# Forgetting-attention kernel: query tiles of the two heads of a pair taken in turn, pairs of light tiles next to pairs of heavy ones

## The chip, the core and the metric

One core of a Trainium2 chip. The metric is the device time of one launch in microseconds (us). The kernel before took 2128.99 us as the median of three runs.

## What is computed

One transformer block on 1024 tokens of width 1024, in float32: a gated feed-forward (SwiGLU), a mixer, a second feed-forward, each behind a modulated RMS norm. Half of the mixer is attention with 8 heads of width 64, the other half a gated linear recurrence (HGRN2) with 4 heads. The change lies in the attention:

```python
for blk in range(S // Q_BLOCK):            # 8 blocks of 128 queries
    q0 = blk * Q_BLOCK
    L = q0 + Q_BLOCK
    s = einsum('bhqd,bhkd->bhqk', q[:, :, q0:L], k[:, :, :L]) * scale
    s = s + F[:, :, q0:L, None] - F[:, :, None, :L]      # F: running sum of the log forget gates
    s = where(kpos <= qpos, s, -inf)
    p = softmax(s, axis=-1)
    outs.append(einsum('bhqk,bhkd->bhqd', p, v[:, :, :L]))
```

Query tile j sees j + 1 blocks of 128 keys, so tile 7 is eight times as much work as tile 0.

## The kernel before

The program is written engine by engine: PE (TensorE), ACT (ScalarE), DVE (VectorE), POOL (GpSimd) and SP (the DMA queue) each have their own list of instructions, carried out in order, and meet through semaphores. The order of the work is written out by hand. PE works on large float32 products in three passes (high and low parts, lines 727 to 729), and these fill most of the time.

The mixer runs in four rounds. Round i does `attention(i)`, the two heads of one pair (rows 0 to 63 and 64 to 127 of the tiles), and then `hgrn(i)`, one head of the recurrence. Round 0's attention stands alone; rounds 1 and 2 and the attention of round 3 come from a hardware loop. `attention` has 18 steps, n = 0 to 17; the table `Q_TILE` says which query tile step n takes, and in the kernel before the head is `n // TT` (TT = 8): steps 0 to 7 are head 0, steps 8 to 15 head 1.

In step n each engine does, in this order:

- PE (line 958): `scores` of tile n into PSUM area 2 (lines 924 to 927; it waits until the exponential of tile n-1 has read that area); then `triples`, pieces of the products of the recurrence's inputs, used as filling, by the table `fill` (three in most steps, two in steps 1 and 15, four in step 17); at odd n from 3 on `pv`, the product with V of the pair of tiles n-3 and n-2 (lines 954, 955; it waits for the low part of tile n-2's transposed probabilities); then `turn_probs`, the transposes of tile n-1 into PSUM area 1 (line 938; they wait for the scaled probabilities n-1 and the low part of tile n-2).
- ACT (line 1422): `exp_tile` n (line 1407), `pT_hi_tile` n-1 (line 1415, rounds the transposes to the high part), and by step number other work: copies of the filling's products, high parts of weights, in step 8 two sigmoids (1448, 1449), in step 10 a logarithm (1452). The function tables of sigmoid and logarithm are not those of the exponential, so a table load stands before and after.
- DVE (line 2032): `row_max` n (1981), by step number `round_lo` (low parts of weights, steps 2, 7, 13), `out_group` (2004, 2006: takes the output of a pair of tiles out of PSUM) and `gate_step` (gate arithmetic and scans, steps 9, 11, 13, 14, 15), then `scale_probs` n (1987, 1989) and `pT_lo_tile` n-1 (1996).

Two tiles 2g and 2g+1 form a pair: one `pv(g)` multiplies both by the same V, so they have to be of one head and neighbours. The score area, the transposes' area and the probabilities of a pair are what the steps hand on to each other.

Of the kernel before, what the change touches and what calls it, by code (L numbers as in the profile page):

```python
# [35 lines left out]
def build(nc, x, c, w_ada, b_ada, g_norm1, ffn1_w_in, ffn1_w_out, g_norm_mix, w_in_mix, b_fgate,  # L36
# [4 lines left out]
    TT = S // P  # L41
# [46 lines left out]
    with ctx:  # L88
# [63 lines left out]
        v_st = ov("v_st", [P, TT, 2, 2, HD], F32R, 16)  # L152
# [331 lines left out]
        ATTN_TURN = 4  # L484
        T_ALL = 4 * KH + 1

        Q_TILE = [*range(TT), 6, 7, 4, 5, 2, 3, 0, 1]

        def qk_tiles(a, n):
            return (stage, qk_f) if n == 0 else (k_stage, k_f)  # L490
# [233 lines left out]
        def _(pe):  # L724
# [184 lines left out]

            def scores(i, n):  # L910

                e, j = n // TT, Q_TILE[n]
                qt = slice(j * P, (j + 1) * P)
                L = (j + 1) * P
                if n == 0:
                    pe.wait_ge(a_lo, 2 * i + 2)
                    pe.wait_ge(aug_loaded, 64 * (i + 1))
                    pe.wait_ge(g_oc, i)
                else:
                    pe.wait_ge(t_exp, 2 * TT * i + n)  # L920
                for hb in range((L + BANK - 1) // BANK):
                    c0, c1 = hb * BANK, min(L, (hb + 1) * BANK)
                    dst = ps[:, 2, hb, 0:c1 - c0]
                    pe.matmul(dst, q_st[e][:, qt], k_st[e][:, c0:c1], start=True, stop=False)  # L924
                    if c1 == L:
                        pe.matmul(ps[:, 2, hb, L - P - c0:L - c0], ident_bf[:, :], causal_bf[:, :], start=False, stop=False)
                    last = pe.matmul(dst, q_aug[e][0:KA, qt], k_aug[e][0:KA, c0:c1], start=False, stop=True)  # L927
                last.then_inc(t_S, 1)

            def turn_probs(i, n):  # L930
                j = Q_TILE[n]
                pe.wait_ge(t_P, 2 * TT * i + n + 1)
                if n == 0:
                    pe.wait_ge(a_vlo, i + 1)
                else:
                    pe.wait_ge(t_lo, 2 * TT * i + n)
                for kb in range(j + 1):
                    last = pe.transpose(ps[:, 1, kb // 4, (kb % 4) * P:(kb % 4 + 1) * P],  # L938
                                        probs[:, n % 2, kb * P:(kb + 1) * P], ident[:, :])
                last.then_inc(t_T, 1)  # L940

            def pv(i, g):
                jg = Q_TILE[2 * g]
                if g == 0:
                    pe.wait_ge(a_vlo, i + 1)
                    pe.wait_ge(g_mixed, i)
                pe.wait_ge(t_lo, 2 * TT * i + 2 * g + 2)
                if g >= 2:
                    pe.wait_ge(t_O, 2 * (TT * i + g - 1))
                for kb in range(jg + 2):  # L950
                    c0 = P if kb == jg + 1 else 0
                    v_both = v_st[:, kb, g // (TT // 2)].rearrange("p s k -> p (s k)")
                    dst = ps[:, 3, g % 2, c0:2 * P]
                    pe.matmul(dst, v_both, pT_hi[:, kb, c0:2 * P], start=kb == 0, stop=False)
                    last = pe.matmul(dst, v_both, pT_lo[:, kb, c0:2 * P], start=False, stop=kb == jg + 1)  # L955
                last.then_inc(t_PV, 1)

            def attention(i, pending):


                n0 = 4 + PER_I * i
                free = [lambda hf: pe.wait_ge(a_g, 2 * i + 2),
                        lambda hf: pe.wait_ge(m_copied, 2 + 10 * i + 1 + hf),
                        lambda hf: pe.wait_ge(m_copied, 2 + 10 * i + 3 + hf),
                        lambda hf: pe.wait_ge(m_copied, 2 + 10 * i + 5 + hf)]
                fill = [0, 3] + [5 + 3 * n for n in range(6)] + [23 + 3*n for n in range(8)] + [46, 49, 48 + I_BESIDE]
                for n in range(2 * TT + 2):
                    if n < 2 * TT:
                        scores(i, n)

                    for t in range(fill[n], fill[n + 1]):
                        unit = t // 16
                        triples(n0 + unit, unit % 2, 0, t % 16, t % 16 + 1, free[unit])
                    if n == 0 and pending:
                        turn_back(hgrn_rms, dec[:, 1], i)
                    if n >= 3 and n % 2 == 1:
                        pv(i, (n - 3) // 2)
                    if 1 <= n <= 2 * TT:
                        turn_probs(i, n - 1)
# [218 lines left out]
        def _(act):  # L1198
# [202 lines left out]
            def exp_tile(i, n):  # L1401
                j = Q_TILE[n]
                L = (j + 1) * P
                act.wait_ge(t_max, 2 * TT * i + n + 1)
                if n >= 2:
                    act.wait_ge(t_T, 2 * TT * i + n - 1)
                act.activation(probs[:, n % 2, 0:L], pair(2)[:, 0:L], ACT.Exp, bias=neg_max[:, n % 2:n % 2 + 1],  # L1407
                               accum_out=row_sum[:, n % 2:n % 2 + 1]).then_inc(t_exp, 1)

            def pT_hi_tile(i, n):  # L1410
                j = Q_TILE[n]
                act.wait_ge(t_T, 2 * TT * i + n + 1)
                if n and n % 2 == 0:
                    act.wait_ge(t_PV, TT * i + n // 2)
                act.activation(pT_hi[:, 0:j + 1, (n % 2) * P:(n % 2 + 1) * P],  # L1415
                               pair(1)[:, 0:(j + 1) * P].rearrange("p (t k) -> p t k", k=P), ACT.Copy).then_inc(t_hi, 1)
# [264 lines left out]
        def _(dve):  # L1681
# [296 lines left out]
            def row_max(i, n):  # L1978
                L = (Q_TILE[n] + 1) * P
                dve.wait_ge(t_S, 2 * TT * i + n + 1)  # L1980
                dve.tensor_reduce(neg_max[:, n % 2:n % 2 + 1], pair(2)[:, 0:L], AX_X, ALU.max, negate=True
                                  ).then_inc(t_max, 1)
# [14 lines left out]
                                  half(pT_hi).bitcast(F32), ALU.subtract).then_inc(t_lo, 1)  # L1997

            def out_group(i, g):
                e, jg = g // (TT // 2), Q_TILE[2 * g]  # L2000
                r = slice(HD * e, HD * e + HD)
                dve.wait_ge(t_PV, TT * i + g + 1)
                dst = mixed[r, i, jg * P:(jg + 2) * P]
                dve.tensor_copy(dst, ps[HD:P, 3, g % 2, 0:2 * P]).then_inc(t_O, 1)
                dve.wait_ge(t_O, 2 * (TT * i + g) + 1)
                dve.tensor_tensor(dst, ps[0:HD, 3, g % 2, 0:2 * P], dst, ALU.add).then_inc(t_O, 1)
# [25 lines left out]
            def attention(i, pending):  # L2032
                for n in range(2 * TT + 2):
                    if n < 2 * TT:
                        row_max(i, n)
                        if n == 1 and pending:
                            mix_hgrn_out(i)
                        if n in (2, 7, 13):
                            round_lo(i, {2: 1, 7: 2, 13: 3}[n])
                        if n >= 4 and n % 2 == 0:  # L2040
                            out_group(i, n // 2 - 2)
                        gate_step(i, n)
                        scale_probs(i, n)
                    if 1 <= n <= 2 * TT:
                        pT_lo_tile(i, n - 1)
                    if n == 0 and pending:
                        rms_inverse(hgrn_rms, i)
                    if n >= 2 * TT:
                        out_group(i, n - 10)
                    if n == 2 * TT:  # L2050
                        dve.wait_ge(g_e, 3 * i + 1)
                        dve.tensor_tensor(kd_cols[:, :], kd_cols[:, :], kk[:, :], ALU.mult).then_inc(g_kdT, 1)
# [331 lines left out]
```

## Time and profile before

| | |
|---|---|
| median of three runs | 2128.99 us (2126.09 to 2130.57) |
| the profiled execution, its own time | 2125.9 us |
| its span | 2124.2 us |
| mean granted clock of PE | 0.98 |
| PE busy | 2049.8 us, 97% |
| PE weight loads busy | 1714.4 us, 81% |
| DVE busy | 1371.2 us, 65% |
| ACT busy | 850.4 us, 40% |

A busy share is an average over the whole launch. The attention parts of the four rounds lie at about 795 to 865, 938 to 1011, 1085 to 1156 and 1228 to 1300 us from the start of the span. The times in the timelines below are from the span's start too, so that the distance between the starts of two neighbouring matmuls is the time that the first one really took of PE.

### The profile page before, as it was taken

What the parts mean: (1) busy time and instruction counts of PE and PEld (TensorE: products, weight loads), DVE (VectorE), ACT (ScalarE), POOL (GpSimd) and SP (SyncE); (2) the same over time, 40 slices, a digit from 0 to 9 for tenths busy, and PEclk for the clock granted to TensorE, in tenths of its full rate; (3) what the DMA queues carried; (4) which work ended last, traced back from release to release, by engine and by line L of the source; (5) the groups of instructions that cost most, each with busy time, mean ns of one, the idle gap of its engine ahead of it and who ended that gap; (6) DMA issues with size and microseconds to landing.
All of it is one profiled execution on the core that took longest, in us unless ns stands there. A gap on an engine that the chain in (4) does not pass through costs nothing.

```text
span 2124.2 us, 27727 instructions
## 1 busy us (share of the span) xinstructions
PE 2049.8 (97%) x9921; PEld 1714.4 (81%) x9921; DVE 1371.2 (65%) x1935; ACT 850.4 (40%) x1219; POOL 123.3 (6%) x211
## 2 busy tenths in 40 slices
PE   4999999999999999999999999999999999999998
PEld 4888888887888877888887878787888888888787
DVE  6977787764565566667577578648766666633334
ACT  5433333232243365456456466324333333322322
POOL 6000000001200000000000000000000000001000
PEclk7999999999999999999999999999999999999999
DMA  9344544338754420110101011232332233254443
GB/s 365 93 141 117 148 138 128 100 99 296 248 188 147 130 66 21 32 30 21 32 22 31 20 31 59 81 99 89 90 89 75 73 89 89 81 211 148 155 154 121
DMA packets 181917, 230.86 MB, mean 109 GB/s; under 512 B 7508, under 2 KB 137676, under 8 KB 180812
## 3 DMA queue, kind: packets, MB, share of 16 engines
q1 hardware_dynamic: 155300, 132.72, 20.8%
q0 software_dynamic: 23424, 84.16, 12.0%
q10 hardware_dynamic: 3112, 12.86, 1.7%
q8 instruction: 57, 0.93, 0.2%
q14 instruction: 24, 0.20, 0.0%
HBM read 189.59 MB, written 40.11 MB: 108 GB/s over the span
## 4 chain that ended last, share of the span: by engine, by line
PE 84%; DVE 5%; ACT 5%; DMA 3%; issue 2%; SPq 0%; POOL 0%; ACTq 0%; DVEq 0%
PE ps L727 25%; PE ps L729 25%; PE ps L728 25%; DMA ada_late<-in_w_ada_dram 1%; PE ps L992 1%; PE ps L938 1%; DMA ada_second<-in_w_ada_dram 1%; PE ps L742 1%; ACT probs L1407 1%; PE ps L924 1%; PE ps L927 1%; PE ps L735 1%; DMA x_rows<-in_x_dram 1%; PE ps L955 1%; ACT pT_hi L1415 1%
## 5 line engine op out<-in xcount | busy, mean ns | idle before, releaser
L727 PE MATMUL ps<-h_hi,w_hi 128*128 128x512 f32 x720 | 292.4, 406 | 12.3 <-DVE h_lo L1739 4.5
L729 PE MATMUL ps<-h_hi,w_lo 128*128 128x512 f32 x720 | 286.4, 398 | 0.0
L728 PE MATMUL ps<-h_lo,w_hi 128*128 128x512 f32 x720 | 285.8, 397 | 0.0
L727 PE MATMUL ps<-da_hi,dw_hi 128*128 128x512 f32 x704 | 277.6, 394 | 4.9 <-DVE dw_lo L1843 4.9
L729 PE MATMUL ps<-da_hi,dw_lo 128*128 128x512 f32 x704 | 275.9, 392 | 0.0
L728 PE MATMUL ps<-da_lo,dw_hi 128*128 128x512 f32 x704 | 275.7, 392 | 0.0
L727 PE MATMUL ps<-T_hi,op_hi 128*128 128x512 f32 x640 | 249.4, 390 | 0.0
L729 PE MATMUL ps<-T_hi,op_lo 128*128 128x512 f32 x640 | 249.0, 389 | 0.0
L728 PE MATMUL ps<-T_lo,op_hi 128*128 128x512 f32 x640 | 249.0, 389 | 0.0
L1214 ACT ACTIVATE op_hi<-S_f 128x512 fp32r<-128x512 f32 x160 | 100.9, 633 | 309.5 <-PE ps L729 299.3
L1840 DVE TENSOR_TENSOR da_lo<-act_raw,da_hi 128x512 fp32r<-128x512 f32 x88 | 60.9, 692 | 214.8 <-ACT da_hi L1263 214.8
L727 PE MATMUL ps<-h_hi,op_hi 128*128 128x512 f32 x480 | 186.8, 389 | 0.0
L728 PE MATMUL ps<-h_lo,op_hi 128*128 128x512 f32 x480 | 186.7, 389 | 0.0
L729 PE MATMUL ps<-h_hi,op_lo 128*128 128x512 f32 x480 | 186.7, 389 | 0.0
L1263 ACT ACTIVATE da_hi<-act_raw 128x512 fp32r<-128x512 f32 x88 | 55.5, 631 | 296.5 <-PE ps L729 284.4
L727 PEld LDWEIGHTS ps<-h_hi,w_hi 128*128 128x128 f32 x720 | 138.9, 193 | 39.6 <-issue 8.7
L729 PEld LDWEIGHTS ps<-h_hi,w_lo 128*128 128x128 f32 x720 | 138.0, 192 | 30.7
L727 PEld LDWEIGHTS ps<-da_hi,dw_hi 128*128 128x128 f32 x704 | 133.3, 189 | 34.1 <-DVE dw_lo L1843 6.2
L728 PEld LDWEIGHTS ps<-h_lo,w_hi 128*128 128x128 f32 x720 | 138.4, 192 | 25.9
L729 PEld LDWEIGHTS ps<-da_hi,dw_lo 128*128 128x128 f32 x704 | 133.3, 189 | 28.1
L728 PEld LDWEIGHTS ps<-da_lo,dw_hi 128*128 128x128 f32 x704 | 133.5, 190 | 27.4
L1854 DVE TENSOR_TENSOR c<-ps,u 128x512 f32<-128x512 f32 x120 | 82.9, 691 | 109.3 <-PE ps L729 109.0
(286 smaller groups left out, 3519.2 us busy)
## 6 DMA issues: line engine op xcount, KB each, us to landing
w_raw<-in_ffn_w_out_dram POOLq DMA_DIRECT2D x84, 512.0 KB, 3.7
raw<-in_ffn_w_in_dram SPq DMA_DIRECT2D x44, 512.0 KB, 5.4
raw_odd<-in_ffn_w_in_dram SPq DMA_DIRECT2D x44, 512.0 KB, 5.8
act_rows<-act_out SPq DMA_DIRECT2D x44, 512.0 KB, 3.5
act_raw<-act_rows SPq DMA_DIRECT2D x88, 256.0 KB, 2.6
ada_ring<-in_w_ada_dram POOLq DMA_DIRECT2D x32, 512.0 KB, 3.8
raw<-in_w_in_mix_dram SPq DMA_DIRECT2D x29, 512.0 KB, 4.0
ada_late<-in_w_ada_dram POOLq DMA_DIRECT2D x24, 512.0 KB, 4.9
```

The costliest lines, as they stand in the source:

```text
L727: pe.matmul(dst, whi, mhi, start=start, stop=False)
L728: pe.matmul(dst, whi, mlo, start=False, stop=False)
L729: return pe.matmul(dst, wlo, mhi, start=False, stop=stop)
L735: last = pe.matmul(bank(bk)[:, c0 + d:c0 + d + 1], ada_sum(v)[:, d * P:(d + 1) * P], ones[:, 0:1], start=True, stop=True)
L742: last = pe.matmul(pair(r.p_)[:, t * r.blocks:(t + 1) * r.blocks], squares[:, t * P:(t + 1) * P], block_ones[:, 0:P:HD] if r.blocks == 2 e ...
L924: pe.matmul(dst, q_st[e][:, qt], k_st[e][:, c0:c1], start=True, stop=False)
L927: last = pe.matmul(dst, q_aug[e][0:KA, qt], k_aug[e][0:KA, c0:c1], start=False, stop=True)
L938: last = pe.transpose(ps[:, 1, kb // 4, (kb % 4) * P:(kb % 4 + 1) * P], probs[:, n % 2, kb * P:(kb + 1) * P], ident[:, :])
L1214: act.activation(op_hi[j][:, :, :], operand_source(j, q), ACT.Copy).then_inc(s_hi, 1)
L1263: act.activation(da_hi[slot][:, :], act_raw[:, parity], ACT.Copy).then_inc(s_dhi, 1)
L1840: dve.tensor_tensor(da_lo[slot][:, :], act_raw[:, parity], da_hi[slot][:, :].bitcast(F32), ALU.subtract).then_inc(s_dlo, 1)
L1854: dve.tensor_tensor(dst, bank(bk), other, ALU.add).then_inc(s_read, 1)
```

## The change

The order of tiles becomes 0, 1 of head 0, then 6, 7 of head 1, 2, 3 of head 0, 4, 5 of head 1, and after that 4, 5 of head 0, 2, 3 of head 1, 6, 7 of head 0 and 0, 1 of head 1. The head comes from a table `HEAD`, where it was computed from the step before. Which instructions there are, on every engine, stays the same in kind, count and sizes.

```diff
--- before.py
+++ after.py
@@ -484,7 +484,8 @@
         ATTN_TURN = 4
         T_ALL = 4 * KH + 1
 
-        Q_TILE = [*range(TT), 6, 7, 4, 5, 2, 3, 0, 1]
+        Q_TILE = [0, 1, 6, 7, 2, 3, 4, 5, 4, 5, 2, 3, 6, 7, 0, 1]
+        HEAD = [n // 2 % 2 for n in range(2 * TT)]
 
         def qk_tiles(a, n):
             return (stage, qk_f) if n == 0 else (k_stage, k_f)
@@ -909,7 +910,7 @@
 
             def scores(i, n):
 
-                e, j = n // TT, Q_TILE[n]
+                e, j = HEAD[n], Q_TILE[n]
                 qt = slice(j * P, (j + 1) * P)
                 L = (j + 1) * P
                 if n == 0:
@@ -949,7 +950,7 @@
                     pe.wait_ge(t_O, 2 * (TT * i + g - 1))
                 for kb in range(jg + 2):
                     c0 = P if kb == jg + 1 else 0
-                    v_both = v_st[:, kb, g // (TT // 2)].rearrange("p s k -> p (s k)")
+                    v_both = v_st[:, kb, HEAD[2 * g]].rearrange("p s k -> p (s k)")
                     dst = ps[:, 3, g % 2, c0:2 * P]
                     pe.matmul(dst, v_both, pT_hi[:, kb, c0:2 * P], start=kb == 0, stop=False)
                     last = pe.matmul(dst, v_both, pT_lo[:, kb, c0:2 * P], start=False, stop=kb == jg + 1)
@@ -1997,7 +1998,7 @@
                                   half(pT_hi).bitcast(F32), ALU.subtract).then_inc(t_lo, 1)
 
             def out_group(i, g):
-                e, jg = g // (TT // 2), Q_TILE[2 * g]
+                e, jg = HEAD[2 * g], Q_TILE[2 * g]
                 r = slice(HD * e, HD * e + HD)
                 dve.wait_ge(t_PV, TT * i + g + 1)
                 dst = mixed[r, i, jg * P:(jg + 2) * P]
```

How it moves the instructions is shown at two places of round 0. The first is ACT in steps 7 to 9, around the two sigmoids. `probs` are the exponentials, `pT_hi` the high part of the transposed probabilities, `f_cols` and `kk` the gates. Before:

```order
L1415 ACTIVATE pT_hi<-ps 128x7x128
L1407 ACTIVATE probs,row_sum<-ps,neg_max 128x896
L1415 ACTIVATE pT_hi<-ps 128x8x128
L1448 ACT_TABLE_LOAD
L1448 ACTIVATE f_cols<-z_b 128x1024
L1449 ACTIVATE kk<-z_b 128x1024
L1407 ACT_TABLE_LOAD
L1407 ACTIVATE probs,row_sum<-ps,neg_max 128x1024
L1415 ACTIVATE pT_hi<-ps 128x7x128
```

With the change (all lines of the file are one higher):

```order
L1416 ACTIVATE pT_hi<-ps 128x5x128
L1408 ACTIVATE probs,row_sum<-ps,neg_max 128x640
L1416 ACTIVATE pT_hi<-ps 128x6x128
L1449 ACT_TABLE_LOAD
L1449 ACTIVATE f_cols<-z_b 128x1024
L1450 ACTIVATE kk<-z_b 128x1024
L1408 ACT_TABLE_LOAD
L1408 ACTIVATE probs,row_sum<-ps,neg_max 128x768
L1416 ACTIVATE pT_hi<-ps 128x5x128
```

The table loads and the sigmoids stand where they stood; the exponentials and the high parts beside them shrink from 7 and 8 blocks of keys to 5 and 6.

The second is DVE in step 14 and the beginning of step 15: `neg_max` is the row maximum of a tile, `mixed` the output of a pair, `z_b` a scan, `pT_lo` the low part of tile 13's transposed probabilities, for which PE's product with V in step 15 waits. Before:

```order
L1981 TENSOR_REDUCE neg_max<-ps 128x1
L2004 COPY mixed<-ps 64x256
L2006 TENSOR_TENSOR mixed<-ps,mixed 64x256
L2023 SCALAR_TENSOR_TENSOR z_b<-ones,f_cols 128x128 x2
L1987 RECIPROCAL row_inv<-row_sum 128x1
L1989 TENSOR_SCALAR probs<-probs,row_inv 128x128
L1996 TENSOR_TENSOR pT_lo<-ps,pT_hi 128x4x128
L1981 TENSOR_REDUCE neg_max<-ps 128x1
L2029 TENSOR_TENSOR kd_cols<-z_b 128x1024
```

With the change:

```order
L1982 TENSOR_REDUCE neg_max<-ps 128x1
L2005 COPY mixed<-ps 64x256
L2007 TENSOR_TENSOR mixed<-ps,mixed 64x256
L2024 SCALAR_TENSOR_TENSOR z_b<-ones,f_cols 128x128 x2
L1988 RECIPROCAL row_inv<-row_sum 128x1
L1990 TENSOR_SCALAR probs<-probs,row_inv 128x128
L1997 TENSOR_TENSOR pT_lo<-ps,pT_hi 128x8x128
L1982 TENSOR_REDUCE neg_max<-ps 128x1
L2030 TENSOR_TENSOR kd_cols<-z_b 128x1024
```

The low part of tile 13 grows from 4 to 8 blocks; all else here keeps its place and size.

## Rows read from the trace of the kernel before

**Rows 1.** The page, busy time, share of the span and instructions of PE.

```profile
PE 2049.8 (97%) x9921; PEld 1714.4 (81%) x9921; DVE 1371.2 (65%) x1935; ACT 850.4 (40%) x1219; POOL 123.3 (6%) x211
```

**Rows 2.** Source line 924 (scores), PE alone: idle time before it (us, times) until.

```profile
  ACT probs L1407: 7.5, 15
```

**Rows 3.** PE's timeline in round 1: start, length, operation, [idle before, releaser].

```profile
963.75 0.50 PE L924 MATMUL ps<-k_st,q_st 128*128 128x512 f32 x1 [0.18 <-ACT probs L1407]
...
966.97 0.28 PE L954 MATMUL ps<-pT_hi,v_st 128*128 128x256 f32 x1
...
968.33 0.95 PE L938 MATMUL ps<-ident,probs 128*128 128x128 f32 x7
969.04 0.48 PE L924 MATMUL ps<-k_st,q_st 128*128 128x512 f32 x1
...
970.08 0.40 PE L727 MATMUL ps<-h_hi,w_hi 128*128 128x512 f32 x1
...
972.16 1.03 PE L938 MATMUL ps<-ident,probs 128*128 128x128 f32 x8
973.62 0.50 PE L924 MATMUL ps<-k_st,q_st 128*128 128x512 f32 x1 [0.43 <-ACT probs L1407]
...
980.38 0.50 PE L924 MATMUL ps<-k_st,q_st 128*128 128x512 f32 x1 [0.74 <-ACT probs L1407]
...
984.12 0.47 PE L924 MATMUL ps<-k_st,q_st 128*128 128x512 f32 x1
...
990.25 0.44 PE L924 MATMUL ps<-k_st,q_st 128*128 128x384 f32 x1 [0.59 <-ACT probs L1407]
...
1000.66 0.36 PE L924 MATMUL ps<-k_st,q_st 128*128 128x256 f32 x1
...
1002.51 0.28 PE L954 MATMUL ps<-pT_hi,v_st 128*128 128x256 f32 x1
```

**Rows 4.** ACT's timeline in the same stretch, same columns.

```profile
947.32 0.58 ACT L1407 ACTIVATE probs<-ps,neg_max 128x384 f32<-128x384 f32 x1 [0.95 <-DVE neg_max L1981]
...
963.60 0.81 ACT L1415 ACTIVATE pT_hi<-ps 128x768 fp32r<-128x768 f32 x1
...
972.47 1.01 ACT L1407 ACTIVATE probs<-ps,neg_max 128x896 f32<-128x896 f32 x1 [2.16 <-DVE neg_max L1981]
...
973.47 1.02 ACT L1415 ACTIVATE pT_hi<-ps 128x1024 fp32r<-128x1024 f32 x1
974.51 1.28 ACT L1448 ACT_TABLE_LOAD   x1
...
979.12 1.11 ACT L1407 ACTIVATE probs<-ps,neg_max 128x1024 f32<-128x1024 f32 x1
...
984.40 1.02 ACT L1415 ACTIVATE pT_hi<-ps 128x1024 fp32r<-128x1024 f32 x1 [0.44 <-PE ps L938]
...
989.21 0.90 ACT L1407 ACTIVATE probs<-ps,neg_max 128x768 f32<-128x768 f32 x1
```

**Rows 5.** DVE's timeline in the same stretch.

```profile
946.74 0.55 DVE L1981 TENSOR_REDUCE neg_max<-ps 128x1 f32<-128x384 f32 x1
...
970.35 1.09 DVE L1996 TENSOR_TENSOR pT_lo<-ps,pT_hi 128x896 fp32r<-128x896 f32 x1 [1.52 <-ACT pT_hi L1415]
971.36 1.08 DVE L1981 TENSOR_REDUCE neg_max<-ps 128x1 f32<-128x896 f32 x1
...
974.52 1.22 DVE L1996 TENSOR_TENSOR pT_lo<-ps,pT_hi 128x1024 fp32r<-128x1024 f32 x1
```

**Rows 6.** PE's timeline, first matmul after the attentions of rounds 1 and 2.

```profile
1011.17 0.47 PE L727 MATMUL ps<-h_hi,w_hi 128*128 128x512 f32 x1 [2.02 <-issue]
...
1156.51 0.47 PE L727 MATMUL ps<-h_hi,w_hi 128*128 128x512 f32 x1 [1.87 <-issue]
```

**Rows 7.** Windows: length, then busy (x) of PE, PEld, DVE, ACT, POOL; PEclk, DMA.

```profile
1013.00:1015.00 2.00, 2.00 (x7) 1.50 (x6) 2.00 (x3) 2.00 (x3) 0.07 (x1) 0.50 0.08 17
1156.00:1158.00 2.00, 1.49 (x7) 1.26 (x8) 2.00 (x2) 1.25 (x2) 2.00 (x4) 1.00 0.06 16
```

## The prediction

> **What bounds the kernel now.** I read the page first: TensorE (PE) is busy 97% of the span [rows 1], so a change costs time only where it lengthens PE's own work or makes PE wait. This one neither adds nor removes a matmul: each head still takes tiles 0 to 7 once per round, and in each of the four rounds the same scores, transposes and products are issued. So the whole effect is in the waits of PE inside `attention`. I read those next, from the view of the score matmul's line: over all four rounds PE stood idle before it for ACT's exponential 15 times, 7.5 us in all [rows 2]. The modelled end of a matmul lies later than the moment at which the next may start: the seven transposes at 968.33 last to 969.28, yet the next score starts at 969.04 [rows 3]. A stall thus costs its idle time plus 0.24, and the 15 cost 7.5 + 3.6 = 11.1 us, about 2.8 a round. Third, the PE timeline of round 1 (rounds 0 to 3) shows where: the scores of steps 7, 9, 10 and 12, at 963.75, 973.62, 980.38 and 990.25 [rows 3]; the two later rounds stall at the same four steps, the first at three of them.
>
> I call "step n" score tile n with what PE does up to the next score: three triples of filler matmuls (2.08 us, 970.08 to 972.16), at odd n the product with V of the pair before, and the transposes of tile n-1. A tile of "b blocks" is query tile b-1. Two times run side by side from one score to the next.
>
> **Cover** is PE's work. From the starts in [rows 3]: a score of 7 blocks 1.04; one of 2 blocks 0.47 (1.85 from 1000.66 to 1002.51, less two triples of 0.69), so 0.11 a block; transposes 0.10 a block (0.71 for 7); a product 1.36 for 6 blocks, the last of half width, so 0.25 a block.
>
> **Chain** is what score n+1 waits for: transposes n-2, pT_hi n-2 (ACT), pT_lo n-2 (VectorE, DVE), then row maximum n, exponential n. From [rows 4, 5]: for 7 blocks the exponential takes 1.01 and the maximum 1.08; for 3 blocks 0.58 and 0.55; pT_hi 0.81 for 6 and 1.02 for 8; pT_lo 1.09 for 7 and 1.22 for 8. Per block that is 0.11 + 0.13 + 0.105 + 0.13. The hand-overs add about 0.5. Check on step 8 before (7 blocks, after 7): 0.5 + 0.92 + 1.01 + 1.08 + 1.01 = 4.5, and 969.04 to 973.62 is 4.58 (pT_lo counts 1.01, since the maximum starts that much after it).
>
> The row to keep in mind: a block more in both tiles lengthens the chain by 0.48 and the cover by 0.21 in an even step and 0.46 in an odd one. The V product in an odd step is of the pair before. Today that pair is about as large as the tile in hand; after the change a light step often has a heavy product and the reverse.
>
> **The change, step by step** (blocks after it: 1 2 | 7 8 | 3 4 | 5 6 | 5 6 | 3 4 | 7 8 | 1 2; before: 1 to 8, then 7 8 | 5 6 | 3 4 | 1 2).
>
> *Scores 7 and 9.* Before they cost 0.18 + 0.24 = 0.42 and 0.43 + 0.24 = 0.67 [rows 3], 1.09 a round. Afterwards steps 6 and 8 both hold 5 blocks. Step 6 has chain 3.1 (pT of 3 blocks) and cover 0.80 + 2.08 + 0.40 = 3.3: no wait. Step 8 has 0.5 + 0.70 + 0.75 + 0.82 + 0.80 = 3.57 against 0.80 + 2.08 + 0.60 = 3.5: 0.1 to 0.2. New ones: score 3, behind a 7-block tile after tile 1. Score, maximum and exponential in line are 1.04 + 0.2 + 1.08 + 1.01 + 0.2 = 3.5 against 1.04 + 2.08 + 0.2 = 3.3: 0.2. Score 5: the pT of a 7-block tile stand before a 3-block one, 0.5 + 0.92 + 1.01 + 0.55 + 0.58 = 3.56 against 0.58 + 2.08 + 0.8 = 3.4: 0.15. Together 0.5 after, so **-0.6**.
>
> *Score 10: the sigmoid.* In step 8 ACT has, behind exponential 8 and pT_hi 7, a table load, two sigmoids and a table load, so that exponential 9 starts at 979.12 [rows 4]. From score 9 to score 10 it is 6.76, of which 0.74 + 0.24 = 0.98 is stall, so the cover is 5.78. The code fixes the place of the sigmoid (step 8), and the tiles around it shrink from 8 to 6 blocks. The cover loses two blocks each in score, V product and transposes, 2 x (0.11 + 0.25 + 0.10) = 0.92. The chain loses two blocks in pT_hi and exponential, 0.42. That adds 0.5 of stall. And pT_hi 7 now starts 0.15 before score 9, because both wait for exponential 8; once that wait is nearly gone, its transposes decide, as they do for pT_hi 9 (984.40, 0.28 after the score at 984.12): some 0.25 later against the score. So **+0.75**.
>
> *Score 12: the logarithm.* The same pattern in step 10, whose tiles shrink too: 6.13 from 984.12 to 990.25, 0.59 + 0.24 = 0.83 of it stall. Cover 5.30 - 0.92 = 4.38; chain 6.13 - 0.42 = 5.71. Stall 1.33: **+0.5**.
>
> *V product of step 15.* Step 15 has two triples, not three, and a score of 2 blocks: 1.85 from its start to the product at 1002.51. That product waits for pT_lo 13. Tile 13 has 4 blocks before and 8 after, and the chain from the score's start is 0.28 + 1.02 + 0.03 + 1.22 + 0.04 = 2.6 (before about 1.6, no wait): **+0.75**, a wait that the trace of before does not have.
>
> *At nothing:* DVE's side work (w_lo, gate arithmetic, scans) keeps its steps. In step 13 it now stands beside the 8-block tile and pushes pT_lo 12 back, for which transposes 13 wait; the cover is score 14, its triples and the slack of step 13, and if that is short it costs 0.1. Nothing moves on the DMA queues: SP's and POOL's waits in a round are on its ends, which keep their counts.
>
> Sum of a round: -0.6 + 0.75 + 0.5 + 0.75 = +1.4 to +1.5, **+6 us** over four. The lower bound takes the new waits at two thirds and the removed ones in full, 0.67 x 2.5 - 1.09 = +0.6 (2.4 in all). The upper takes score 10 at +1.0, score 12 at +0.7, the product at +0.9 and -0.3 for the rest, +2.3 (9.2). The profiled execution took 2125.9, with the sum 2131.9; the median of the runs shown lies 3.1 higher, and I put the sum on that: 2129.0 + 6 = 2135.
>
> **PE's clock.** After the gap of 2.02 before 1011.17 the granted clock stood at 0.50, the level of 1.2 GHz, in the window 1013 to 1015; after the gap of 1.87 before 1156.51 it stayed at 1.00 [rows 6, 7]. The new stalls reach 1.7 and lie shortly one after the other, so I keep a rival for it. [...] The fall after 2.02 of idleness, with PE busy before it, is why the rival keeps a chance.
>
> **Rivals.**
> *No change (2129 to 2132, 0.18).* The +0.75 at the product and the 0.25 of start relation are read from no wait in the trace. Without both, a round has -0.6 + 0.5 + 0.5 = +0.4, 1.6 in all. For it: the small waits depend on tenths. Against it: scores 10 and 12 follow straight from durations.
> *Faster (2124.6, 0.06).* The place is ACT in steps 8 and 10: if the table loads start earlier than I have it, as the tiles before are smaller, the stalls at 10 and 12 stay at 0.98 and 0.83 and only the 1.09 at scores 7 and 9 goes, 4.4 over four rounds. It decides if the sigmoid can start 0.7 earlier against the score; the maximum of tile 8 and transposes 7 stand in the way. The Trainium skill (Perfetto Trace Analysis, Optimization Strategy) recommends interleaving regimes in which different engines are contended. That rule speaks for this change, and by it light beside heavy would gain; the rows agree only for scores 7 and 9.
> *Slower still, by the clock (2139 to 2143, 0.10).* A spell at half clock, some 3 us long like the one at 1011, costs about 1.5; three to five of them on top of the sum give 4 to 8 more.
> *That it does not do what it says* is excluded by the order of the instructions.
>
> **The numbers.** Forecast 2135 (0.66), no change 0.18, the clock 0.10, faster 0.06. About 0.2%, 4.3 us, is what a measurement of this kernel can tell from no change. The forecast's own spread, +2.4 to +9.2, lies partly below that; I give an eighth of its chance, 0.08, to it. So slower is 0.58 + 0.10 = 0.68, same 0.18 + 0.08 = 0.26, faster 0.06. The range takes the no-change case and half of the clock's: 2129.5 to 2141.
>
> **What would show it.** Right: scores 7 and 9 nearly without idle time, score 10 with 1.3 to 1.6 and score 12 with about 1.1 idle, a new wait of a half to 0.9 at the V product before 1003 for pT_lo, small waits at scores 3 and 5; total idle before the score line about 13. Wrong: stalls at 10 and 12 as before, or no wait at that product; or half-clock windows inside `attention` that were not there.

## The result and the profile after

The changed kernel takes 2133.99 us (median of 11 runs, 2128.72 to 2135.28), the kernel before 2127.95 (11 runs, 2122.69 to 2132.99). The ratio is 1.0024, 95% interval 1.0015 to 1.0033: 5.1 us slower, between 3.2 and 7.0 (the ratio is that of the means; the medians lie 6.0 apart). The profiled execution took 2128.72 us, its span is 2126.9.

The page, its span and its busy times:

```profile
span 2126.9 us, 27727 instructions
...
PE 2050.2 (96%) x9921; PEld 1713.2 (81%) x9921; DVE 1372.0 (65%) x1935; ACT 850.8 (40%) x1219; POOL 123.1 (6%) x211
```

PE carries out the same 9921 matmuls as before [rows 1], with 2050.2 us of busy time against 2049.8: no work was added, and what is lost is waiting. The view of the score's line (924 before, 925 now), PE alone:

```profile
  ACT probs L1408: 10.4, 8
```

and of the V product's line:

```profile
  DVE pT_lo L1997: 2.8, 4
```

Against 7.5 us in 15 waits [rows 2] it is 10.4 in 8, two a round, and 2.8 in four new ones: 13.2 in all. (The forecast had about 13 before the score line alone; the small waits that it counted there show no idle time.) The timeline of PE in round 1 shows where they stand:

```profile
939.62 0.36 PE L925 MATMUL ps<-k_st,q_st 128*128 128x256 f32 x1
941.47 0.48 PE L925 MATMUL ps<-k_st,q_st 128*128 128x512 f32 x1
...
944.98 0.50 PE L925 MATMUL ps<-k_st,q_st 128*128 128x512 f32 x1
...
949.31 0.42 PE L925 MATMUL ps<-k_st,q_st 128*128 128x384 f32 x1
...
952.94 0.51 PE L925 MATMUL ps<-k_st,q_st 128*128 128x512 f32 x1
...
965.45 0.47 PE L925 MATMUL ps<-k_st,q_st 128*128 128x512 f32 x1
...
969.07 0.50 PE L925 MATMUL ps<-k_st,q_st 128*128 128x512 f32 x1
...
975.69 0.44 PE L925 MATMUL ps<-k_st,q_st 128*128 128x384 f32 x1 [1.54 <-ACT probs L1408]
978.89 0.47 PE L925 MATMUL ps<-k_st,q_st 128*128 128x512 f32 x1
...
984.60 0.50 PE L925 MATMUL ps<-k_st,q_st 128*128 128x512 f32 x1 [1.06 <-ACT probs L1408]
...
992.97 0.31 PE L925 MATMUL ps<-k_st,q_st 128*128 128x128 f32 x1
...
996.35 0.36 PE L925 MATMUL ps<-k_st,q_st 128*128 128x256 f32 x1
...
999.04 0.39 PE L955 MATMUL ps<-pT_hi,v_st 128*128 128x256 f32 x1 [0.69 <-DVE pT_lo L1997]
...
1006.49 0.28 PE L956 MATMUL ps<-pT_lo,v_st 128*128 128x128 f32 x1
1008.45 0.47 PE L728 MATMUL ps<-h_hi,w_hi 128*128 128x512 f32 x1 [1.69 <-issue]
```

These are the scores of steps 1 to 5, 8 to 12, 14 and 15, the V product of step 15, and the last matmul of the last V product. Against [rows 3]: the idle time before score 9 is gone, before score 10 it has grown from 0.74 to 1.54, before score 12 from 0.59 to 1.06, and the V product waits 0.69. ACT's timeline around the sigmoids, beside [rows 4]:

```profile
969.20 0.81 ACT L1416 ACTIVATE pT_hi<-ps 128x768 fp32r<-128x768 f32 x1 [0.18 <-PE ps L939]
970.03 1.28 ACT L1449 ACT_TABLE_LOAD   x1
...
974.65 0.90 ACT L1408 ACTIVATE probs<-ps,neg_max 128x768 f32<-128x768 f32 x1
```

The time from the table load to the exponential is the same 4.6 us as before, whatever tiles stand beside it. And pT_hi 7 now waits for its transposes and starts 0.13 after score 9 (969.07), where it started 0.15 before. DVE's low part of tile 13, with 8 blocks, ends at 998.92, just before the product that waited for it:

```profile
997.69 1.23 DVE L1997 TENSOR_TENSOR pT_lo<-ps,pT_hi 128x1024 fp32r<-128x1024 f32 x1
```

**One length for all runs.** In what follows the *length* of an attention runs from the score of step 1 to the last matmul of the last V product. It leaves out step 0, which in several rounds stands at half clock. It is 1006.49 - 939.62 = 66.87 here; in the kernel before, round 1, it is 64.91:

```profile
943.96 0.36 PE L924 MATMUL ps<-k_st,q_st 128*128 128x256 f32 x1
...
1008.87 0.28 PE L955 MATMUL ps<-pT_lo,v_st 128*128 128x128 f32 x1
```

| length, us | round 0 | round 1 | round 2 | round 3 |
|---|---|---|---|---|
| before | 65.10 | 64.91 | 64.90 | 64.86 |
| changed | 66.61 | 66.87 | 66.86 | 66.85 |
| more | 1.51 | 1.96 | 1.96 | 1.99 |

Together +7.4 us. Round 0 says less than the others because its step 1 still stood partly at half clock in the kernel before (2.19 us, against 1.78 now); from score 2 on it loses 1.92, which makes 7.8 for the four. The timed difference is 5.1, and the spans of the two profiled executions differ by 2.7 only. In rounds 1 and 2 the hardware loop jumps back behind the attention, and the gap there, 2.02 and 1.87 before [rows 6], is 1.69 and 1.42 now. That need not be an effect of the change: in the profiled execution of experiment 1's second kernel, which has the same waits, the gaps are 2.94 and 1.76. The larger part is PE's clock, for which the last part of the experiments corrects.

### The profile page after: what moved, and what is told of

The parts are those of the page before. It is cut to its first block, busy times and chain, and to the rows that moved or that the text cites. A ratio compares the mean times of both kernels' runs of the same rounds, so it can differ in the third digit from the quotient of the medians.

```text
span 2126.9 us, 27727 instructions
## 1 busy us (share of the span) xinstructions
PE 2050.2 (96%) x9921; PEld 1713.2 (81%) x9921; DVE 1372.0 (65%) x1935; ACT 850.8 (40%) x1219; POOL 123.1 (6%) x211
## 4 chain that ended last, share of the span: by engine, by line
PE 85%; DVE 5%; ACT 4%; DMA 3%; issue 2%; SPq 0%; POOL 0%; ACTq 0%; DVEq 0%
PE ps L728 25%; PE ps L729 25%; PE ps L730 25%; PE ps L993 1%; DMA ada_late<-in_w_ada_dram 1%; PE ps L939 1%; PE ps L925 1%; PE ps L928 1%; DMA ada_second<-in_w_ada_dram 1%; PE ps L743 1%; PE ps L956 1%; PE ps L955 1%; PE ps L736 1%; DMA x_rows<-in_x_dram 1%; DVE A L2122 0%
```

## The experiments

Rounds 1 to 3 of an execution agree within 0.1 us, while the total moves by several microseconds between runs of the same kernel. So the lengths carry the argument, and the totals stand beside them. Lengths are of round 1; the idle times at the score and at the V product are sums over the four rounds.

**1. Heads alone, tiles alone.** The table of tiles of before with the alternating heads, and the reverse:

```diff
-        Q_TILE = [0, 1, 6, 7, 2, 3, 4, 5, 4, 5, 2, 3, 6, 7, 0, 1]
+        Q_TILE = [*range(TT), 6, 7, 4, 5, 2, 3, 0, 1]
```

> Heads in turn, but the tiles in the order of before (0 to 7, then 6 7 4 5 2 3 0 1). Theory (only the sizes of neighbouring tiles count): every instruction has the size it had, so no difference: within 0.2% of before, stalls of PE at scores 7, 9, 10 and 12 as before (0.18, 0.43, 0.74, 0.59 idle), no wait at the V product of step 15. Rival (alternating heads costs something of its own, 5 us of it): about +5 us.

```diff
-        HEAD = [n // 2 % 2 for n in range(2 * TT)]
+        HEAD = [n // TT for n in range(2 * TT)]
```

> The new order of tiles (0 1 6 7 2 3 4 5, 4 5 2 3 6 7 0 1) with the heads as before. Theory: all of the change, +5 to +6 us; idle 1.5 before score 10, 1.1 before score 12, 0.7 before the V product of step 15. Rival (the heads): no difference to before.

Heads alone: length 64.95, total ratio 0.9995 (0.9981 to 1.0008), and the score's line

```profile
  ACT probs L1408: 7.4, 15
```

Tiles alone: length 66.86, ratio 1.0039 (1.0022 to 1.0056), 10.3 us in 8 waits at the score and 2.8 in 4 at the product. So taking the heads in turn costs nothing that can be seen, and the order of the sizes is all of it.

**2. One half of the order at a time**, heads as before:

```diff
-        Q_TILE = [*range(TT), 6, 7, 4, 5, 2, 3, 0, 1]
+        Q_TILE = [0, 1, 6, 7, 2, 3, 4, 5, 6, 7, 4, 5, 2, 3, 0, 1]
```

> The new order in steps 0 to 7 only (0 1 6 7 2 3 4 5), steps 8 to 15 and heads as before. Theory: the first half moves the small waits (score 7 goes, scores 3 and 5 come) and lightens the V product of step 9, from tiles 6 and 7 to 4 and 5: idle before score 10 rises from 0.74 to about 1.1. In sum +0.1 to +0.5 a round, 0 to +2 us, no difference that can be told. Rival (the heavy pair at steps 2 and 3, beside the start of a round, is what costs): +4 us or more, with a large wait at score 3 or 4.

```diff
-        Q_TILE = [*range(TT), 6, 7, 4, 5, 2, 3, 0, 1]
+        Q_TILE = [*range(TT), 4, 5, 2, 3, 6, 7, 0, 1]
```

> The new order in steps 8 to 15 only (4 5 2 3 6 7 0 1), steps 0 to 7 and heads as before. Theory: most of the loss is here, +1.4 a round, +5 to +6 us: idle before score 12 about 1.06, before the V product of step 15 0.7, before score 10 about 1.0. Rival: both halves cost about the same, +2.5 us here.

First half: length 64.98 (+0.07), ratio 1.0003 (0.9986 to 1.0020). Second half: 66.55 (+1.64), ratio 1.0019 (1.0007 to 1.0032), with the wait at the product whole (2.8 us in 4) and 9.0 us in 11 waits at the score. The loss is in steps 8 to 15. The 1.0 expected for the idle time before score 10 is there in both halves: 1.03 in round 1 of each.

The whole change is 0.25 more than the two halves together, and nearly all of that is in step 9. PE waits at score 10 in all four kernels, so it is ACT's chain that sets the length of step 9: 6.76 before, 6.56 with the first half (pT_hi 7 is shorter), 6.60 with the second (exponential 9 is shorter). Both savings together would give 6.40; the whole change has 6.62. In each half pT_hi 7 still starts just before score 9; first half, then second half:

```profile
973.57 0.81 ACT L1416 ACTIVATE pT_hi<-ps 128x768 fp32r<-128x768 f32 x1
973.71 0.50 PE L925 MATMUL ps<-k_st,q_st 128*128 128x512 f32 x1 [0.18 <-ACT probs L1408]
...
970.62 1.03 ACT L1416 ACTIVATE pT_hi<-ps 128x1024 fp32r<-128x1024 f32 x1
970.73 0.50 PE L925 MATMUL ps<-k_st,q_st 128*128 128x512 f32 x1
```

It is 0.14 and 0.11 before it, where the whole change has it 0.13 after. So the late start of pT_hi 7 comes only when both halves are in place, and it costs what they do not.

**3. The short step.** One triple of the filling moves from step 16 to step 15:

```diff
-                fill = [0, 3] + [5 + 3 * n for n in range(6)] + [23 + 3*n for n in range(8)] + [46, 49, 48 + I_BESIDE]
+                fill = [0, 3] + [5 + 3 * n for n in range(6)] + [23 + 3*n for n in range(8)] + [47, 49, 48 + I_BESIDE]
```

> The changed kernel with one triple of the filling moved from step 16 to step 15, which then has three and hides the low part of tile 13. Theory: the wait of 0.7 before the V product of step 15 goes (at most 0.1 idle), 0.7 to 0.9 a round, so about 3 us of the 5 to 6 come back: +2.5 us against before. Rival (the wait only moves, to the transposes of tile 15 in step 16 or to the loop's end): no gain, +5 us.

Length 66.23, so 0.64 less; no idle time is left at the V product, and none came elsewhere (10.5 us in 8 waits at the score). The product does not start earlier for it:

```profile
1006.80 0.36 PE L925 MATMUL ps<-k_st,q_st 128*128 128x256 f32 x1
...
1009.50 0.38 PE L955 MATMUL ps<-pT_hi,v_st 128*128 128x256 f32 x1
```

It comes 2.70 us after its score, as in the changed kernel (2.69, from 996.35 to 999.04). The low part still sets its start, and PE now has 1.85 + 0.69 = 2.54 of work beside it, so 0.16 of wait is left that shows no idle time. That is why the gain is a little under the 0.7 to 0.9 expected. The total is 2131.63 (ratio 1.0019, 1.0003 to 1.0035): 2.4 us under the changed kernel's median, 1.1 by the ratios, with intervals that overlap. The lengths say 2.6 for four rounds, the stretch at half clock that follows here left out.

The profiled execution of this kernel is itself of use. It took 2142.71 us, 14 more than that of the changed kernel, at a mean clock of 0.972 where that had 0.982. In round 0, right after the wait at score 10, the clock fell:

```profile
836.15 0.44 PE L925 MATMUL ps<-k_st,q_st 128*128 128x384 f32 x1 [1.59 <-ACT probs L1408]
...
836.96 0.51 PE L729 MATMUL ps<-h_lo,w_hi 128*128 128x512 f32 x1
837.27 0.63 PE L730 MATMUL ps<-h_hi,w_lo 128*128 128x512 f32 x1
...
840.26 0.94 PE L939 MATMUL ps<-ident,probs 128*128 128x128 f32 x6
840.95 0.48 PE L925 MATMUL ps<-k_st,q_st 128*128 128x512 f32 x1
```

```profile
833.00:836.00 3.00, 1.56 (x14) 1.32 (x13) 0.70 (x1) 2.97 (x4) 0.00 (x0) 1.00 0.00 0
837.50:840.50 3.00, 3.00 (x9) 2.22 (x9) 2.08 (x6) 0.67 (x2) 0.00 (x0) 0.50 0.00 0
841.00:844.00 3.00, 3.00 (x17) 2.42 (x16) 1.92 (x3) 2.74 (x3) 0.00 (x0) 1.00 0.00 0
```

The third number from the end is the granted clock (columns as in [rows 7]). From score 10 to score 11 this took 4.80 us, 1.60 more than the 3.20 in the changed kernel (975.69 to 978.89). So a wait of 1.6 us inside dense matmuls can be followed by a stretch at 1.2 GHz. It is the exception: none of the four such waits of the changed kernel was followed by one, nor the four of the second kernel of experiment 1, nor the other three of this execution.

**4. The table loads of step 8.** The two sigmoids become tangents of half the argument, a function in the exponential's table; the constants are halved and folded into DVE's products:

```diff
-                        act.activation(f_cols[:, :], z_b[:, :], ACT.Sigmoid).then_inc(g_sig, 1)
-                        act.activation(kk[:, :], z_b[:, :], ACT.Sigmoid, scale=-1.0).then_inc(g_sig, 1)
+                        act.activation(f_cols[:, :], z_b[:, :], ACT.Tanh, scale=0.5).then_inc(g_sig, 1)
+                        act.activation(kk[:, :], z_b[:, :], ACT.Tanh, scale=-0.5).then_inc(g_sig, 1)
...
-                    dve.tensor_scalar(kk[:, :], kk[:, :], one_less_lb[:, bass.ds(i, 1)], None, ALU.mult
+                    dve.tensor_scalar(kk[:, :], kk[:, :], one_less_lb[:, bass.ds(i, 1)], one_less_lb[:, bass.ds(i, 1)],
+                                      ALU.mult, ALU.add
...
-                dve.tensor_tensor(lb[:, :], lb_e[:, 0, :], one_less_lb[:, :], ALU.mult)
-                dve.tensor_tensor(one_less_lb[:, :], lb_e[:, 1, :], one_less_lb[:, :], ALU.mult).then_inc(s_lbe, 1)
+                dve.scalar_tensor_tensor(lb[:, :], lb_e[:, 1, :], 0.5, lb_e[:, 0, :], ALU.mult, ALU.add).then_inc(s_lbe, 1)
+                dve.wait_ge(s_lbe, 6)
+                dve.tensor_tensor(lb[:, :], lb[:, :], one_less_lb[:, :], ALU.mult)
+                dve.scalar_tensor_tensor(one_less_lb[:, :], lb_e[:, 1, :], 0.5, one_less_lb[:, :], ALU.mult, ALU.mult
+                                         ).then_inc(s_lbe, 1)
```

In the order of before:

> The order of before, with the two sigmoids of step 8 as hyperbolic tangents of half the argument, which stand in the exponential's table, so that two table loads (2.56 us of ACT) go; scale and offset are folded into the products that DVE does anyway. Theory (score 10 waits for ACT's work in step 8): its idle time of 0.74 goes, part of it comes back at score 11 (0.3) as the ordinary chain; -0.5 to -0.9 a round, -2 to -3.5 us. Rival (something else holds score 10): no change at score 10.

In the new order:

> The changed order with the same tangents. Theory: the idle 1.5 before score 10 goes whole, -1.6 to -1.8 a round against the changed kernel, so about -7 us against it and -1 to -2 against before; scores 12 and the V product keep 1.06 and 0.7. Rival: the wait at score 10 is the chain through the low part of tile 7 and stays above 0.5.

In the order of before ACT does step 8 and step 9 without a load:

```profile
968.35 1.02 ACT L1415 ACTIVATE pT_hi<-ps 128x1024 fp32r<-128x1024 f32 x1
969.26 1.05 ACT L1448 ACTIVATE f_cols<-z_b 128x1024 f32<-128x1024 f32 x1
970.20 1.06 ACT L1449 ACTIVATE kk<-z_b 128x1024 f32<-128x1024 f32 x1
971.79 1.12 ACT L1407 ACTIVATE probs<-ps,neg_max 128x1024 f32<-128x1024 f32 x1 [0.53 <-DVE neg_max L1981]
```

and PE's wait at score 10 is gone. The score's line sums to

```profile
  ACT probs L1407: 2.9, 11
```

Length 63.94 in the order of before (-0.97, a little more than the 0.5 to 0.9 expected) and 65.08 in the new order (-1.79, as expected). The totals are another matter: 2116.53 (ratio 0.9942, 0.9922 to 0.9962) in the order of before, three times the 3.6 us that the four lengths give (0.74 + 0.97 + 1.00 + 0.89). In the new order it is 2131.46 (1.0013, 0.9999 to 1.0027): some 7 us should have come off the changed kernel, and 2.5 did; 1 to 2 us less than before were expected. I ran the first a second time, the same file:

> The same kernel as t1_before_tanh, which took 11.5 us less than before where its attentions explain 3.8. Theory A (the rest is in when PE's clock falls to half in the recurrence parts, which shifts with every change of length and from run to run): attention 63.95 again, the total between -4 and -12 us. Theory B (the tangents save time elsewhere too): -10 us or more again with the same number of half-clock stretches as before.

It took 2120.41 (ratio 0.9964, 0.9952 to 0.9977), 7.2 us less than the median of before in its series, with a length of 63.90. Theory B wanted 10 or more. In the profiled executions PE stood at half clock for 87 us before, for 73 and 76 with the tangents in the order of before, and for 108 with them in the new order (added up from windows of 1 us). Of the 35 us between the smallest and the largest, 31 lie between 780 and 1400 us, and there outside the attentions but for the first steps of a round. This fits theory A, and the part at one clock below bears it out. Why one program has fewer half-clock stretches than another is open.

**5. No table load in the attention.** The logarithm of step 10 is left out too (a scaled copy of its length stands in its place, and the recurrence computes something else), in the new order, in that of before, and in the new order with the moved triple:

```diff
-                        act.activation(f_cols[:, :], f_cols[:, :], ACT.Ln, bias=ln_floor[:, 0:1]).then_inc(g_ln, 1)
+                        act.activation(f_cols[:, :], f_cols[:, :], ACT.Copy, scale=-0.1).then_inc(g_ln, 1)
```

> The changed order with tangents and with the logarithm of step 10 left out (a scaled copy of the same length in its place, so the recurrence computes something else), which takes away the other two table loads. Theory: idle before score 12 goes too; left are the small waits and 0.7 at the V product. Per round 1.0 less than with the tangents alone, -4 us against t2_after_tanh. Rival: score 12 is held by the scans and weights of step 11 on DVE and keeps over half of its 1.06.

> The order of before, with tangents and with the logarithm of step 10 left out as in n2_after_noload (a scaled copy, so the recurrence computes something else). From the first score after step 0 to the last V product, an attention took 64.9 us before and 63.95 with the tangents. Theory: scores 7 and 9 keep their waits, score 12 loses the little it had left, so 63.7 to 63.8, slightly less than the 63.9 of n2_after_noload: with no table load inside, the two orders differ by 0.1 to 0.2 only, where they differed by 1.96. Rival (the new order costs something beside the table loads and the V product): 63.0 or less, over 0.8 under n2.

> n2_after_noload (new order, no table loads inside, logarithm left out) with the triple moved from step 16 to step 15. Theory: the wait at the V product goes too, 63.9 - 0.65 = 63.2 us per attention, about 0.5 less than the order of before without table loads: then light beside heavy is the better order, and its loss was all in two fixed neighbours, the table loads and the short step. Rival: 63.7 or more, no better than the order of before.

| | before's order | new order | new order, triple moved |
|---|---|---|---|
| all loads | 64.91 | 66.87 | 66.23 |
| tangents | 63.94 | 65.08 | |
| no loads | 63.55 | 63.87 | 63.32 |

Without loads the new order shows no idle time for ACT before any score, where the order of before still has its small ones. Its line reads

```profile
  ACT probs L1407: 2.2, 7
```

in the order of before; in the new order the exponential does not stand in that view at all, and only the 2.8 us at the V product are left. With the triple moved these are gone too, and the new order is the shorter one, by 0.23 in round 1 and by 0.30 and 0.32 in rounds 2 and 3. The triple was not moved in the order of before, which has no wait at the product that this could take away. Leaving out the logarithm took 1.21 off the new order, where 1.0 was expected. Between the two orders 0.5 was expected in favour of the new one, and for the order of before 63.7 to 63.8 where 63.55 was measured: the sign is right, its size half. In total these kernels took 2119.53 (before's order), 2120.22 (new) and 2118.20 (new, triple moved), too close together to rank them as they stand.

**The totals at one clock.** Every execution comes with its mean granted clock, and in the 71 of the kernel before that accompany the experiments, time and clock go together: a straight line through them falls by 1.45 us for each 0.001 of clock, and they scatter around it by 1.6 us. This is an estimate from these executions, not a law. Carried along that line to the same clock, the means of the kernels differ from before by this much, with the sum of the four lengths (from score 2 on, without the half-clock stretch of experiment 3) beside it. The changed kernel's +4.7 is against these 71, where the +5.1 above is against 11 others.

| us against before | mean clock | mean time as measured | at before's clock | lengths |
|---|---|---|---|---|
| changed | 0.981 | +4.7 | +8.7 | +7.8 |
| heads alone | 0.979 | -0.2 | +0.6 | +0.2 |
| tiles alone | 0.980 | +7.3 | +9.8 | +7.8 |
| first half | 0.978 | +0.5 | +0.6 | +0.4 |
| second half | 0.980 | +5.1 | +8.0 | +6.7 |
| changed, triple moved | 0.978 | +5.4 | +6.1 | +5.2 |
| tangents, before's order | 0.983, 0.981 | -11.4, -8.0 | -4.3, -3.4 | -3.9, -3.9 |
| tangents, new order | 0.977 | +3.8 | +2.8 | +0.6 |
| no loads, before's order | 0.980 | -8.6 | -5.2 | -5.6 |
| no loads, new order | 0.981 | -8.0 | -4.1 | -4.3 |
| no loads, new order, triple moved | 0.980 | -10.3 | -6.9 | -6.9 |

The totals now follow the lengths, mostly within 1 us, which is about how well each mean is known, and at worst 2.2 (the two new orders with 2.0 and 2.2 too much stay unexplained). So the attention accounts for the change, and the timed 5.1 is smaller than the loss because the executions of the changed kernel had a higher clock than those of before (0.981 against 0.978). Whether that comes of the change or of chance no run shows.

## Why the prediction was right

The forecast was 2135, or +6 us; measured are 2134.0 and +5.1 (3.2 to 7.0). The mechanism held: the waits are where they were put. That the two totals are so close is in part luck, for two errors cancel. The sum of a round, +1.4 to +1.5, was too small by a quarter (1.96 in round 1, 7.8 in all), and a clock higher than that of before gave back about 4 us (estimate above), which the forecast did not have. By its steps:

- *Scores 7 and 9 against new small waits: -0.6 a round.* The idle times at 7 and 9 went, as said. What was mis-sized is what came instead. Summing the rest, 1.96 = 0.80 (score 10) + 0.47 (score 12) + 0.84 (product, by its distance from the score) + x gives x = -0.15, so the small waits make about 0.9 where 0.5 was put. They show no idle time, as each is shorter than or about as long as the 0.24 by which modelled ends overlap; they are seen in the distance of starts. Step 2 took 3.51 (941.47 to 944.98) against a cover of 3.3, step 4 3.63 (949.31 to 952.94) against 3.4 (the three terms written there add up to 3.46), step 8 3.62 (965.45 to 969.07) against 3.5: these are the 0.5 or so that were foreseen. Step 14 took 3.38 (992.97 to 996.35), and by the forecast's price of 0.10 a block its cover is 2.79 + 0.40 = 3.19 (2.79 is what it took before, with 4 blocks less to transpose). These 0.2 are probably the wait for pT_lo 12, which the forecast put at nothing or 0.1. The rest is not placed. The first half of the order, which the expectation had at +0.1 to +0.5 a round, is +0.07.
- *Score 10: +0.75.* Measured +0.80 in idle time. The relation that I had argued and not seen, pT_hi 7 late against score 9 once that no longer waits, is there: from 0.15 before it to 0.13 after it, 0.28 where 0.25 was put. Only with both halves of the order in place does it appear (experiment 2). Taking out the loads takes the wait away.
- *Score 12: +0.5.* Measured +0.47; step 11 took 5.71 (978.89 to 984.60), the forecast's chain to the hundredth.
- *V product of step 15: +0.75.* Measured 0.69 idle, and by starts 2.69 against the cover of 1.85, so 0.84; the chain had been put at 2.6. With the triple 0.64 came back. This was the term without a row of its own.
- *Nothing elsewhere.* Step 14 apart, no run speaks against it. The gaps where the loop jumps back were shorter by 0.33 and 0.45 in the profiled execution, but they differ as much between executions of kernels with the same waits.
- *The clock rival.* Its mechanism exists: it came once in twelve such waits, in experiment 3, at a price of 1.6 where 1.5 was assumed. But in the timed executions the clock went the other way.
- *The faster rival* had the right idea in the wrong place. Light beside heavy is better where only the tiles' own chain limits, by 0.2 to 0.3 a round, and the fixed neighbours cost 2.2 (1.96 lost where 0.23 is won without them). The Trainium skill (Perfetto Trace Analysis, Optimization Strategy) says that performance may be improved by interleaving regimes in which different engines are the most contended. Taken for light and heavy tiles, this is borne out in experiment 5 once the triple is moved (63.32 against 63.55), and not with the table loads in place (66.87 against 64.91).
- *The no-change rival* falls with the product's wait and the start relation, both measured.

The kernel that beats both is the order of before with the tangents: 0.9942 and 0.9964 of the time of before in two series. Of that the attentions explain 3.6 us, 0.2%; the rest goes with the clock.

## What to carry to other kernels

In a loop of steps written out by hand, tiles of different size are one list and the side work tied to step numbers is another; before reordering the first, look which steps carry the long fixed blocks (table loads, short fillings) and keep the largest cover of PE beside them. Compute for each step the two times that run side by side and compare them: the loss is the sum of what the chain has too much, and slack in other steps does not pay it back. For effects of a few microseconds measure the stretch itself in the trace, and compare totals only beside their granted clock, since here the clock moved them by more than the effect.

## What was not expected of the hardware

- PE's granted clock fell to half 0.9 us after the end of a wait of 1.59 us between dense matmuls (experiment 3), while the waits of 1.59, 1.54, 1.54 and 1.51 at the same step of the changed kernel had no such sequel. Matmuls ran before the wait and again before the fall.
- The mean granted clock differs between near-identical programs, 0.977 to 0.983 over the runs of each, and 0.001 of it goes with about 1.45 us of total (estimate above). What makes a program have more or fewer half-clock stretches stays open.
- The gap of PE where the hardware loop jumps back is not the same each time: from 1.42 to 3.25 us over all profiled executions. What fills it the profile calls only "issue", and it stays open.
- A switch of ACT's table costs the load and nothing more: the load at 970.03 follows 0.02 after pT_hi ends, and in [rows 4] both loads and both sigmoids together take 4.61 (974.51 to 979.12). The Trainium skill (ScalarE: Activation LUTs, What ACT_TABLE_LOAD costs) gives about 2.66 us for a switch, of which 1.28 is the load. The rows show 1.28 alone, and the measurement decides.
